# A delta-rule stage regrouped by product shape, a mask product in rounded float32, and one weight remainder moved

### What does this kernel compute?

```python
# gated delta rule, per head and chunk
sol = lax.linalg.triangular_solve(lower, rhs, left_side=True, lower=True, unit_diagonal=True)
u, w = jnp.split(sol, 2, axis=-1)
v_new = u_i - jnp.einsum('bhcd,bhde->bhce', w_i, state)
...
# stick-breaking attention
strict = key_pos[None, :] < tq[:, None]
z = jnp.einsum('bqhd,bkhd->bhqk', qb, k) * scale
log_1m = jnp.where(strict, jax.nn.log_sigmoid(-z), 0.0)
log_stick = lax.cumsum(log_1m, axis=3, reverse=True) - log_1m
a = jnp.where(strict, jnp.exp(jax.nn.log_sigmoid(z) + log_stick), 0.0)
...
h = h + mix @ w_out[i]
gate = jax.nn.sigmoid(rmsnorm(h, ln_ple[i]) @ w_ple_gate[i])
h = h + gate * rmsnorm(p[i] @ w_ple[i], ple_norm[i])
```

### What does the change do?

The end products are issued in two loops, all of u first and then all of w, each loop ending with a signal; VectorE's two copies wait for one signal each. The mask product takes its identity and its table from copies rounded to float32r, which ScalarE writes during the projections (the identity in each layer, the table in the first, in place); a pad aligns the table. The remainder of the first unit of the output projection is taken two evacuations later.

```diff
+    parts["pad1"] = np.zeros((P, -sum(v.shape[1] for v in parts.values()) % 8))
     parts["before"] = np.where(q[:, None] < q[None, :], 0.0, NEG)
...
+                    pe.wait_ge(s["ident_r"], 1)
                     if layer == 0:
-                        pe.wait_ge(s["picks"], 1)
+                        pe.wait_ge(s["picks"], 2)
...
-                    nc.scalar.activation(pick_r[:, :], con[:, x:y], ACT.Copy).then_inc(s["picks"], 1)
+                    nc.scalar.activation(ident_r[:, :], c("ident"), ACT.Copy).then_inc(s["ident_r"], 1)
+                    if layer == 0:
+                        nc.scalar.activation(pick_r[:, :], con[:, x:y], ACT.Copy).then_inc(s["picks"], 1)
+                        nc.scalar.activation(before_r[:, :], c("before"), ACT.Copy).then_inc(s["picks"], 1)
...
                     for hd in range(2):
+                        for b in range(NB):
+                            ins = nc.tensor.matmul(BK[2][:, b * P + hd * HD:b * P + hd * HD + HD],
+                                                   tri_t[t % 2][hd][:, b, :],
+                                                   qkv[:, 6 + t, b * P + hd * HD:b * P + hd * HD + HD], start=True,
+                                                   stop=True)
+                    ins.then_inc(s["uw_mm"], 1)
+                    for hd in range(2):
                         cols = slice(hd * HD, hd * HD + HD)
                         for b in range(NB):
-                            nc.tensor.matmul(BK[2][:, b * P + hd * HD:b * P + hd * HD + HD], tri_t[t % 2][hd][:, b, :],
-                                             qkv[:, 6 + t, b * P + hd * HD:b * P + hd * HD + HD], start=True, stop=True)
                             ins = nc.tensor.matmul(BK[3][cols, blk_of(b)], k_be[t % 2][:, b, cols],
                                                    tri_t[t % 2][hd][:, b, :], start=True, stop=True)
                     ins.then_inc(s["uw_mm"], 1)
...
-                    dve.wait_ge(s["uw_mm"], t + 1)
+                    dve.wait_ge(s["uw_mm"], 2 * t + 1)
                     nc.vector.tensor_copy(u_k, view(BK[2])).then_inc(s["uw_ready"], 1)
+                    dve.wait_ge(s["uw_mm"], 2 * t + 2)
                     nc.vector.tensor_copy(w_t, BK[3][:, :]).then_inc(s["uw_ready"], 1)
...
-                        ins = mm(bank[:, at_:at_ + P], c("ident"), c("before"), start=False, stop=True,
+                        ins = mm(bank[:, at_:at_ + P], ident_r[:, :], before_r[:, :], start=False, stop=True,
...
                             for n in range(2, DC):
-                                if n == 4:
+                                if n == 6:
                                     dve_split(dve, s, st, 0, o + U2_PLE + 2)
                                 dve_ple(dve, s, st, n)
```

More of the change, by code:

```diff
@@ L1345, in block2 @@
                               "l2_mm", "l2_root", "l2_done", "l2_sq", "sp_a", "g_rows", "g_exp",
-                              "rows_mm", "row_hi", "row_lo", "picks", "tok_ready", "tok_exp", "last_exp", "kb_ready",
+                              "rows_mm", "row_hi", "row_lo", "picks", "ident_r", "tok_ready", "tok_exp", "last_exp", "kb_ready",
                               "pre_mm", "pre_read", "dec", "low0", "tri0", "eg_ready", "qg_ready",
@@ L1606, in block2 @@
                 sp_b = cl("sp_b", [P, 1280])
+                before_r = Layout(nc, con_at + 4 * at["before"][0], 4 * P)("before_r", [P, P], F32R)
                 stick = cl("stick", [P, 1280])
@@ L1974, in block2 @@
                 o_sq = ring("o_sq", [P, NB, P])
+                ident_r = Layout(nc, ring_at + 8192, 512)("ident_r", [P, P], F32R)
+                assert ring_at + 8192 + 512 <= m.end
                 dl = Layout(nc, ring_at, 8192)
@@ L2657, in _ @@
                                     act_dup(act, s)
-                                if n == 2 and layer == 0:
+                                if n == 2:
                                     act_picks(act, s)
```

### What did one profiled run look like?

The page is one execution under the profiler, slowest core; times in us unless marked ns, Lnnn a source line. Parts: engine busy times, 40 slices in busy tenths (PEclk is TensorE's granted clock), DMA queues, the critical chain, the costliest instruction groups (busy, mean ns, idle before and its releaser), DMA issues. The chain is left out here.

```text
span 3973.3 us, 46667 instructions
## 1 busy us (share of the span) xinstructions
PE 3835.5 (97%) x17822; PEld 3060.2 (77%) x17822; DVE 2334.2 (59%) x3213; ACT 1510.8 (38%) x2185; POOL 509.8 (13%) x366
## 2 busy tenths in 40 slices
PE   8999989999999998999999999999999999999997
PEld 6888658888788875788877677788877767878886
DVE  5445766445544475644467665675567765575656
ACT  3224643223322365422343543343343453343333
POOL 1001721000100055100020012200010002220002
PEclk9999989999999999999999999999999999999999
DMA  4333203333233330333332100122233110022222
GB/s 151 96 97 111 68 16 96 97 100 109 86 96 99 102 96 11 88 96 96 100 108 80 43 22 1 48 96 96 96 108 106 57 39 1 11 80 96 95 96 80
DMA packets 87019, 315.01 MB, mean 79 GB/s; under 512 B 10016, under 2 KB 10400, under 8 KB 86176
## 3 DMA queue, kind: packets, MB, share of 16 engines
q1 hardware_dynamic: 83664, 302.43, 24.3%
q10 hardware_dynamic: 3152, 9.74, 0.8%
HBM read 307.94 MB, written 2.10 MB: 78 GB/s over the span
## 5 line engine op out<-in xcount | busy, mean ns | idle before, releaser
L383 ACT ACTIVATE wh<-raw 128x1024 fp32r<-128x1024 f32 x564 | 597.5, 1059 | 1630.8 <-PE ps L403 1317.1
L401 PE MATMUL ps<-xh,wh 128*128 128x512 f32 x2336 | 917.9, 393 | 15.9 <-DVE xl L466 9.2
L402 PE MATMUL ps<-xl,wh 128*128 128x512 f32 x2336 | 910.9, 390 | 0.0
L403 PE MATMUL ps<-xh,wl 128*128 128x512 f32 x2336 | 910.7, 390 | 0.0
L387 DVE TENSOR_TENSOR wl<-raw,wh 128x1024 fp32r<-128x1024 f32 x564 | 696.2, 1234 | 182.0 <-ACT wh L383 181.1
L401 PEld LDWEIGHTS ps<-xh,wh 128*128 128x128 f32 x2336 | 439.8, 188 | 112.3 <-issue 19.8
L402 PEld LDWEIGHTS ps<-xl,wh 128*128 128x128 f32 x2336 | 439.9, 188 | 94.1 <-issue 3.6
L403 PEld LDWEIGHTS ps<-xh,wl 128*128 128x128 f32 x2336 | 439.8, 188 | 91.9
L401 PE MATMUL ps<-fh,wh 128*128 128x512 f32 x1016 | 397.1, 391 | 4.0 <-DVE wl L387 4.0
L402 PE MATMUL ps<-fl,wh 128*128 128x512 f32 x1016 | 395.4, 389 | 0.0
L403 PE MATMUL ps<-fh,wl 128*128 128x512 f32 x1016 | 395.4, 389 | 0.0
(11 more groups left out here) (465 smaller groups left out, 5568.5 us busy)
## 6 DMA issues: line engine op xcount, KB each, us to landing
raw<-in_w SPq DMA_DIRECT2D x564, 512.0 KB, 3.5
con<-in_consts SPq DMA_DIRECT2D x1, 2053.5 KB, 14.0
h<-in_x SPq DMA_DIRECT2D x4, 512.0 KB, 7.0
p_t<-in_p ACTq DMA_DIRECT2D x4, 512.0 KB, 4.3
w1k<-in_w1c ACTq DMA_DIRECT2D x2, 1024.0 KB, 4.8
w1v<-in_w1c ACTq DMA_DIRECT2D x2, 1024.0 KB, 6.9
out<-h SPq DMA_DIRECT2D x8, 256.0 KB, 2.1
dup_k<-roped ACTq DMA_DIRECT2D x8, 128.0 KB, 3.4
```

The costliest lines, as they stand in the source:

```text
L383: nc.scalar.activation(wh[k % 2][:, :], raw[k % 4][:, :], ACT.Copy).then_inc(s["w_hi"], 1)
L401: nc.tensor.matmul(DB[k % 2][:, :], a, hi(q), start=(q == order[0]), stop=False)
L402: nc.tensor.matmul(DB[k % 2][:, :], a, lo(q), start=False, stop=False)
L403: last = nc.tensor.matmul(DB[k % 2][:, :], b, hi(q), start=False, stop=(q == order[-1]))
```

### How long did it take before?

| | before |
|---|---|
| median of three runs | 3974.84 us |
| profiled execution | 3975.11 us, span 3973.3 us |
| TensorE products busy | 3835.5 us (97%) |
| VectorE busy | 2334.2 us (59%) |
| ScalarE busy | 1510.8 us (38%) |
| GpSimd busy | 509.8 us (13%) |
| end products, second kind (L1806) | 96 records, idle of VectorE's copy behind them 29.8 us in 6 |
| mask product (L1877) | 64 records, median 326 ns |

### Did it help?

The kernel needs nearly the same time, 0.46% less.

The kernel after takes 3953.39 us (median of 7 runs, 3951.66 to 3968.14) against 3974.84 us before: 21.45 us less by the medians. The ratio over all runs is 0.9954 with an interval of 0.9945 to 0.9963, which would be 18.3 us. The forecast was 3958 us. The runs of one kernel spread with TensorE's mean granted clock (the share of its full speed that the chip lets it have): the slowest of these seven, 3968.14 us, had 0.981, the others 0.985 or 0.986.

What follows compares the result with a forecast made beforehand. TensorE was taken to set the pace where the change acts. Savings of 10.3 + 0.5 + 2.5 + 3.5 = 16.8 us from 3974.8 gave 3958 us, with a range of 3948 to 3968 us.

Steps and rivals of the forecast that it cites:

- End products: End products of a head pair: grouping by shape saves 1.7 us, 10.3 us over three pairs in two layers.
- Early signal: First copy of the end products: VectorE gains some 0.6 us of lead per pair, counted as 0.5 us in all.
- Mask: Mask product: one record less saves about 0.12 us on each of 32 products, 3.8 us, counted as 2.5 us.
- Moved remainder: Projection units: moving the remainder removes nearly all 4.2 us of TensorE's waits, 0.7 us taken back, 3.5 us net.
- The clock: Behind these stages: longer low-clock stretches eat the gain, kernel ends near 3988 us; chance of slower 0.04.

### Why was the prediction right in its time, and where its steps missed?

The main cause of the gain is the grouping of the end products by shape. With the grouping and its second signal alone the kernel went from 3974.87 to 3959.83 us, 15.0 of the 21.45 us: each of six blocks of end products fell from 5.82 to 3.45 us, and the stretches from one pair's block to the next shrank by as much (63.3 to 60.9 and 43.4 to 41.0 us), so 6 x 2.37 = 14.2 us show whole. The Trainium skill, "TensorEngine Tiling (Array Packing)", section Key Properties, says "Changing tiling mode (not just tile) drains the TensorE"; the trace agrees, with 0.17 us of idle before the weight load when the shape goes from half width back to full.

- **End products, forecast 10.3 us.** The mechanism was right and the term too small. It priced every grouped record at 0.128 us, from sixteen full-width records in 2.05 us. That figure holds the tail of the last record, and the half-width records are shorter: the first group took 1.94 us, the second 1.51, that is 0.121 and 0.094 us a record. The idle of 0.17 us was also taken to stand at every switch. The trace has it only at the return to full width, so 7 x 0.17 = 1.2 of the 2.37 us of a block; the rest lies in the closer spacing of the records. The sum did not suffer by that, as it priced whole rounds. That the shape costs, and not any change of the part of the array in use, is borne out by one run: with the half-width products taking the two halves in turn their group fell further, from 1.51 to 1.02 us.
- **Early signal, forecast 0.5 us.** With VectorE's first copy made to wait for both groups, the stretch from the third end products to the small projection was 0.4 us longer in the layer that stayed at the full clock. The median was 10 us worse (3963.59 against 3953.39 us), with four of six runs at a mean clock of 0.980 to 0.982; this the forecast did not see, and its mechanism is not settled.
- **Mask, forecast 2.5 us.** This step failed. The product did become shorter, from 0.42 to 0.26 us, 0.16 us where 0.12 was assumed. But with the rounded mask and its copies left out the changed kernel took 3953.94 us (ratio 0.9951), against 3953.39 with them (0.9954), and with the rounded mask alone the kernel was slower than before, ratio 1.0017. The saving is given back: in the first level of the second head pair the granted clock falls to 0.51 and sixteen products take 3.72 us instead of 1.95. Each layer wins 1.2 us ahead of the first end products; between the first and the second it takes 61.8 us with the rounded mask, 60.9 without.
- **Moved remainder, forecast 4.2 us less 0.7 given back, 3.5 us.** Right in kind, and it depends on what else is changed. TensorE's waits of 2.41 and 1.82 us vanish, and a wait of 1.03 and 1.04 us comes up at the product that sums the squares, more than the 0.7 us allowed for both layers. Alone it won 1.5 and 2.0 us in its stretch, the 3.5 us of the forecast, but by luck: more was given back, and a low-clock stretch in the second layer went away. In the whole time no gain can be told from the spread (0.9995). On top of the grouping it is worth 3959.83 - 3953.94 = 5.9 us by the medians, and 4.3 us when each is set against its own runs of the kernel before (3974.87 and 3973.25 us). In the profiled executions the stretch falls from 21.9 to 18.8 us in each layer: with the grouping alone the wait of 2.40 us is followed by products at 0.63 us, at the low clock, and without the wait they run at 0.39 us.
- **The clock, named as the way to a slower kernel.** It did move, both ways. The stretch at 0.66 in the tail of the second layer is gone in the profiled execution, where the way from the third end products to the small projection fell by 3.6 us against 3.0 in the first layer; and a new stretch at 0.51 came with the mask.

Together: 15.0 us from the grouping, 5.9 from the remainder on top, and about nothing from the mask, 20.9 of 21.45 us. The time was forecast within 5 us in part by luck: two terms that were too small and one that brought nothing leaned against each other.

Two things stay open. The rounded mask products come four times in a layer, and in the profiled kernel after the clock falls at the third time only; why there is not known. And 2.2 us of the difference between the profiled executions lies in the first block, where none of the changed instructions runs: from 500 to 585 us the granted clock is 0.82 in the kernel before and in the one with the grouping alone, and 0.86 in the six others, with and without the rounded mask. With one trace of each kernel it can't be said what decides that.

### What carries over to other kernels?

Where TensorE alternates between products that use the array in different shapes, look at the idle of the weight loads marked "issue", and group by shape whatever order the data allow; price the grouped run from records of that same width. A record saved in a stretch where TensorE never idles is not yet time saved: read the granted clock of the next stretch as well. And a wait that TensorE has in front of dense products may cost more than its length, if the products behind it run at the low clock: here its removal took 3.1 us off a stretch, for a wait of 2.40 us and with 1.04 us of another wait given back.

### What did the runs show of the hardware that was not expected?

- Half-width products that change the half of the array's columns from one product to the next are faster than runs of one half: with the second group of end products issued that way its sixteen records took 1.02 us instead of 1.51, 0.064 against 0.094 us each. The Trainium skill, "TensorEngine Tiling (Array Packing)", section Key Properties, says that different tiles can load weights and multiply in parallel; this trace agrees.
- The granted clock fell to half with TensorE busy without a gap: 8.00 of 8.00 us busy before it, then 0.51 over 6 us. In the same place with the plain mask it stayed at 1.00. All four profiled kernels with the rounded mask have this fall and none of the four without it. What in the mask's part of the change does it, the shorter product or something else, was not tried.
- A float32 product of 128 columns stands as two records and its rounded form as one; the slot of the mask product shrank from 0.42 to 0.26 us, not to half.
